# Order of the last weight fetches of an expert stage, a last down product by column quarters, and a later scan input

**Profile.** How to read it: one execution, slowest core, us unless ns; L and a number is a source line. 1 busy time by engine, 2 the same in 40 slices (tenths; PEclk the granted TensorE clock), 3 DMA queues, 4 the chain that set the end, 5 groups by cost and what they waited for, 6 DMA issues and landing times.

```text
span 887.2 us, 10179 instructions
## 1 busy us (share of the span) xinstructions
PE 773.6 (87%) x4008; PEld 379.5 (43%) x4008; DVE 400.1 (45%) x903; ACT 188.8 (21%) x465; POOL 41.6 (5%) x94
## 2 busy tenths in 40 slices
PE   6997979999989997577799999999998899777757
PEld 5553444544545443133265444445445444333312
DVE  5999999522242111011069999991315211111101
ACT  4132225311221111000130342443014111110101
POOL 4400000500000000000040000000000000000000
PEclk9999999999999999889899999999999999999888
DMA  9544112297599999999962442224795999999994
GB/s 340 237 190 190 30 71 90 95 382 313 252 367 429 428 426 423 429 428 425 422 285 96 189 190 95 95 96 182 301 420 223 385 426 426 424 428 428 428 423 198
DMA packets 26628, 259.64 MB, mean 293 GB/s; under 512 B 3280, under 2 KB 3536, under 8 KB 7120
## 3 DMA queue, kind: packets, MB, share of 16 engines
q1 hardware_dynamic: 26288, 258.85, 71.2%
q10 hardware_dynamic: 288, 0.08, 0.1%
HBM read 257.87 MB, written 1.05 MB: 292 GB/s over the span
## 4 chain that ended last, share of the span: by engine, by line
PE 44%; DMA 24%; DVE 24%; issue 4%; ACT 2%; SPq 1%; POOL 0%; DVEq 0%; POOLq 0%
DMA arena<-in_w_gate_up 16%; PE psum L1644 8%; DMA ssm_w<-in_w_down 8%; PE psum L2057 7%; PE psum L1978 6%; PE psum L2043 4%; DVE arena L1301 3%; PE psum L2073 3%; PE psum L1862 3%; PE psum L2082 2%; DVE arena L1320 2%; DVE arena L1312 2%; PE psum L1679 2%; DVE arena L1313 2%; PE psum L1810 2%
## 5 line engine op out<-in xcount | busy, mean ns | idle before, releaser
L1810 PE MATMUL psum<-ringA,hT 128*128 128x512 f32 x256 | 113.1, 594 | 0.6 <-issue 0.6
L2057 PE MATMUL psum<-ringA,arena 128*32 128x512 f32 x640 | 82.7, 657 | 29.9 <-DMA ringA<-in_w_gate_up 25.1
L1559 DVE SCALAR_TENSOR_TENSOR arena<-arena,psum 128x256 f32<-128x256 f32 x16 | 6.7, 421 | 185.3 <-ACT arena L1017 185.3
L1644 PE MATMUL psum<-ringA,arena 128*128 128x512 f32 (+1 forms) x176 | 72.5, 567 | 2.8 <-ACT arena L882 1.4
L1810 PEld LDWEIGHTS psum<-ringA,hT 128*128 128x128 f32 x256 | 47.6, 191 | 57.1 <-issue 57.1
L2043 PEld LDWEIGHTS psum<-arena 128*128 128x128 f32 x512 | 59.9, 195 | 21.1 <-issue 21.1
L2043 PE MATMUL psum<-arena 128*128 128x128 f32 x512 | 63.0, 282 | 5.3 <-issue 4.0
L2057 PE MATMUL psum<-arena 128*32 128x512 f32 x384 | 46.6, 614 | 23.7 <-DMA arena<-in_w_gate_up 20.6
L2057 PEld LDWEIGHTS psum<-ringA,arena 128*32 128x32 f32 x640 | 22.1, 116 | 88.3 <-issue 64.5
L1978 PE MATMUL psum<-ringA,hT 128*128 128x512 f32 x128 | 57.2, 597 | 1.7 <-ACT hT L970 1.2
L1571 DVE COPY arena<-psum 128x512 f32<-128x512 f32 x16 | 11.1, 691 | 93.8 <-PEq L2137 74.7
(11 more groups left out here) (243 smaller groups left out, 985.1 us busy)
## 6 DMA issues: line engine op xcount, KB each, us to landing
ringA<-in_w_gate_up SPq DMA_DIRECT2D x40, 2048.0 KB, 21.9
arena<-in_w_gate_up SPq DMA_DIRECT2D x24, 2048.0 KB, 21.4
ringA<-in_w_mixing SPq DMA_DIRECT2D x42, 1024.0 KB, 7.3
ringB<-in_w_down SPq DMA_DIRECT2D x10, 2048.0 KB, 19.8
arena<-in_w_down SPq DMA_DIRECT2D x6, 2048.0 KB, 24.3
ssm_w<-in_w_down SPq DMA_DIRECT2D x6, 1024.0 KB, 28.7
hT<-in_w_down SPq DMA_DIRECT2D x6, 1024.0 KB, 26.8
x<-in_w_down SPq DMA_DIRECT2D x4, 1024.0 KB, 18.5
```

What stands on the lines that cost most here:

```text
L1644: last = mm(dst, lhs(c), rhs(c), start=c == 0, stop=c == n - 1, **kw)
L1810: last = mm(bank(4 + g % 2), hT[:, c, tt * P:(tt + 1) * P], w[:, c, :], start=c == 0, stop=c == KC - 1)
L2057: last = mm(psum[e * SLOT:(e + 1) * SLOT, par, :], gathered[:, n, e * SLOT:(e + 1) * SLOT], half[:, e, :, c, :], start=n == 0, stop=n == K ...
```

**Starting point.**

| what | value |
|---|---|
| time, median of 3 | 887.25 us (887.14 to 887.89) |
| time of the profiled execution | 888.97 us |
| its span | 887.2 us |
| TensorE busy | 773.6 us (87%) |
| VectorE, ScalarE busy | 400.1 us (45%), 188.8 us (21%) |
| moved by DMA | 259.64 MB, mean 293 GB/s |

**Task.**

```python
for l in range(DEPTH):
    ...                                   # u = part of h @ w_in[l]
    bu = jnp.einsum('blgi,gpi->blgp', uf.astype(jnp.complex64), b_bar)
    _, states = lax.associative_scan(_scan_combine, (a, bu), axis=1)
    ...
    x = x + merged @ w_out[l]
    h = rmsnorm(x, norm_ffn_g[l])
    for e in range(N_EXPERTS):
        hidden = jax.nn.silu(t @ w_exp_gate[e]) * (t @ w_exp_up[e])
        out = out + (hidden @ w_exp_down[e]).astype(jnp.float32) * combine[:, e:e + 1]
    x = x + out
```

**Patch.** The queue fetches the last gate and up unit (number 15) behind the down units 12 and 13. TensorE does the first half of the last quad's gate and up, then the down product and the scatter of the last but one quad, then the second half; ScalarE and VectorE keep to that order. The last down unit (columns 512 to 1023) is fetched, multiplied, copied and scattered as two quarters of 256 columns, its weights laid out on the host to match. In layer two `inputs(1)` comes behind `u_proj(2)`.

```diff
@@ SyncE
-                    if k < 2:
+                    if n == NUNIT - 1:
+                        for q, loaded in enumerate((down_loaded[k], extra_loaded)):
+                            sp.dma_start(last_quarter(q), w_down_end[l, 1, :, q * 2 * D:(q + 1) * 2 * D]).then_inc(loaded, 16)
+                    elif k < 2:
...
                     if n == NUNIT - 4:
                         load_gate_up(n + 2)
-                        load_gate_up(n + 3)
                     if n > 4:
                         load_down(n)
                     load_down(n + 1)
+                    if n == NUNIT - 4:
+                        load_gate_up(n + 3)
@@ VectorE
+                def last_down_hi(q):
+                    dve.wait_ge(down_psum, upto(l, down_psum, NQUAD + 7 + 4 * q))
+                    dve.tensor_copy(down[:, 512 + q * 256:768 + q * 256], bank((3, 0)[q], 0, 256)).then_inc(down_sbuf_hi, 1)
@@ TensorE, layer two's mixing part
                     inputs(0)
+                    u_proj(2)
                     inputs(1)
-                    u_proj(2)
                     u_proj(3)
@@ TensorE, experts
+                def last_down_hi(q):
+
+                    n = NUNIT - 1
+                    if q:
+                        pe.wait_ge(extra_loaded, upto(l, extra_loaded, 64))
                     else:
+                        pe.wait_ge(down_loaded[n % UNITS_B], (use_b(l, n) + 1) * 16)
+                    quarter = last_quarter(q).rearrange("p (e c n) -> p e c n", e=QUAD, c=2)
+                    for c in range(2):
+                        for e in range(QUAD):
+                            last = mm(psum[e * SLOT:(e + 1) * SLOT, (3, 0)[q], 0:256], hiddenT[:, c, e * SLOT:(e + 1) * SLOT],
+                                      quarter[:, e, c, :], start=c == 0, stop=c == 1)
+                            if c == 1:
+                                last.then_inc(down_psum, 1)
...
                     if p == NQUAD - 2:
-                        gate_up_quad(NQUAD - 1)
+                        gate_up_quad(NQUAD - 1, (0,))
                     down_quad(p)
                     if p == 2:
                         many = crowded(pe, l)
+                scatter_quad(NQUAD - 2)
+                gate_up_quad(NQUAD - 1, (1,))
                 turn_quad(NQUAD - 1)
-                scatter_quad(NQUAD - 2)
-                for i in range(2):
-                    last_down(i)
-                    last_scatter(i)
+                last_down_lo()
+                last_down_hi(0)
+                last_scatter_lo()
+                last_down_hi(1)
+                last_scatter_hi(0)
+                last_scatter_hi(1)
```

More of the change, by code:

```diff
@@ L273, in build @@
         selT_sbuf = of_layer("selT_sbuf", 8)
-        down_psum = of_layer("down_psum", 15)
+        down_psum = of_layer("down_psum", 19)
         down_sbuf_lo = of_layer("down_sbuf_lo", 8)
-        down_sbuf_hi = of_layer("down_sbuf_hi", 8)
+        down_sbuf_hi = of_layer("down_sbuf_hi", 9)
         moe_psum = of_layer("moe_psum", 4)
-        extra_loaded = of_layer("extra_loaded", 48)
+        extra_loaded = of_layer("extra_loaded", 64)
         x_low_ready = of_layer("x_low_ready", 2)
@@ L455, in use_b, with last_quarter @@
             return l * B_USES[n % UNITS_B] + n // UNITS_B
+        def last_quarter(q):
+            k = (NUNIT - 1) % UNITS_B
+            return ringB[:, 2 * k + q, :]
         def crowded(eng, l):
@@ L1028, in _ @@
                 for p in range(NQUAD):
+                    gate_tanh(p, p % 2)
                     if p < NQUAD - 1:
-                        gate_tanh(p, p % 2)
                         gathered_out(p + 1)
                     turned(p, p % 2)
-                    if p == NQUAD - 2:
-                        gate_tanh(p + 1, (p + 1) % 2)
                     down_lo(p)
@@ L1569, in down_hi @@
                 def down_hi(p):
-                    dve.wait_ge(down_psum, upto(l, down_psum, p + 1 if p < NQUAD - 1 else NQUAD + 7))
+                    dve.wait_ge(down_psum, upto(l, down_psum, p + 1))
                     dve.tensor_copy(down[:, 512:], bank(3)).then_inc(down_sbuf_hi, 1)
+                def last_down_hi(q):
+                    dve.wait_ge(down_psum, upto(l, down_psum, NQUAD + 7 + 4 * q))
+                    dve.tensor_copy(down[:, 512 + q * 256:768 + q * 256], bank((3, 0)[q], 0, 256)).then_inc(down_sbuf_hi, 1)
                 for p in range(NQUAD):
+                    swiglu(p, p % 2)
                     if p < NQUAD - 1:
-                        swiglu(p, p % 2)
                         gathered_out(p + 1)
@@ L1581, in _ @@
                         pick(p + 2, p % 2)
-                    if p == NQUAD - 2:
-                        swiglu(p + 1, (p + 1) % 2)
-                    down_hi(p)
+                    if p < NQUAD - 1:
+                        down_hi(p)
                     if p == 2:
                         many = crowded(dve, l)
+                last_down_hi(0)
+                last_down_hi(1)
                 def shift_ranks(r):
@@ L2095, in gather_quad, with gate_up_quad @@
                     gather(p % 2, gathered_lo_psum, gathered_hi_psum, range(KC if p else KC - 2))
-                def gate_up_quad(p):
+                def gate_up_quad(p, parts=(0, 1)):
                     pe.wait_ge(gathered_lo, upto(l, gathered_lo, p + 1))
@@ L2102, in gate_up_quad @@
                         pe.wait_ge(selT_sbuf, upto(l, selT_sbuf, p - 1))
-                    for half in range(2):
+                    for half in parts:
                         n = 2 * p + half
@@ L2111, in gate_up_quad @@
                             gate_up(n % UNITS_A, half * KC // 2, p % 2, (h,)).then_inc(gate_up_free[n % UNITS_A], 1)
-                    pe.drain().then_inc(hidden_psum, 1)
+                    if parts[-1]:
+                        pe.drain().then_inc(hidden_psum, 1)
                 def turn_quad(p):
@@ L2137, in down_quad, with last_down_lo @@
                     pe.drain().then_inc(down_psum, 1)
-                def last_down(i):
+                def last_down_lo():
                     pe.wait_ge(hiddenT_sbuf, upto(l, hiddenT_sbuf, NQUAD))
-                    n = NUNIT - 2 + i
+                    n = NUNIT - 2
                     k = n % UNITS_B
-                    pe.wait_ge(down_loaded[k], (use_b(l, n) + 1) * (32 if k >= 3 else 16))
+                    pe.wait_ge(down_loaded[k], (use_b(l, n) + 1) * 32)
                     for c in range(2):
                         for e in range(QUAD):
-                            last = mm(psum[e * SLOT:(e + 1) * SLOT, 2 + i, :], hiddenT[:, c, e * SLOT:(e + 1) * SLOT],
+                            last = mm(psum[e * SLOT:(e + 1) * SLOT, 2, :], hiddenT[:, c, e * SLOT:(e + 1) * SLOT],
                                       down_unit(k, e)[:, c * 512:(c + 1) * 512], start=c == 0, stop=c == 1)
@@ L2150, in last_down, with last_scatter_lo, last_scatter_hi @@
                                 last.then_inc(down_psum, 1)
[L2152 to L2157, removed]
-                    else:
-                        pe.wait_ge(down_sbuf_hi, upto(l, down_sbuf_hi, NQUAD))
+                def last_down_hi(q):
+                    n = NUNIT - 1
+                    if q:
+                        pe.wait_ge(extra_loaded, upto(l, extra_loaded, 64))
+                    else:
+                        pe.wait_ge(down_loaded[n % UNITS_B], (use_b(l, n) + 1) * 16)
[6 more added lines that the diff above has]
+                                last.then_inc(down_psum, 1)
+                def last_scatter_lo():
+                    pe.wait_ge(selT_sbuf, upto(l, selT_sbuf, NQUAD))
+                    pe.wait_ge(down_sbuf_lo, upto(l, down_sbuf_lo, NQUAD))
                     for tt in range(TT):
-                        mm(bank(4 + 2 * tt + i), selT[:, par, tt * P:(tt + 1) * P], down[:, i * 512:(i + 1) * 512],
+                        mm(bank(4 + 2 * tt), selT[:, (NQUAD - 1) % 2, tt * P:(tt + 1) * P], down[:, 0:512],
                            start=False, stop=True).then_inc(moe_psum, 1)
+                def last_scatter_hi(q):
+                    pe.wait_ge(down_sbuf_hi, upto(l, down_sbuf_hi, NQUAD + q))
+                    for tt in range(TT):
+                        last = mm(bank(5 + 2 * tt, q * 256, (q + 1) * 256), selT[:, (NQUAD - 1) % 2, tt * P:(tt + 1) * P],
+                                  down[:, 512 + q * 256:768 + q * 256], start=False, stop=q == 1)
+                        if q:
+                            last.then_inc(moe_psum, 1)
                 gather_quad(0)
@@ L2255, in laid_out @@
     split = lambda w: w.reshape(DEPTH * NQUAD, QUAD, P, 2, D).transpose(0, 3, 2, 1, 4)
+    end = a["w_exp_down"].reshape(DEPTH, NE, P, 2, D)[:, NE - QUAD:]
     chunks = lambda w: split(w).reshape(DEPTH * NQUAD, 2, P, QUAD, 2, 2, DE).transpose(0, 1, 2, 4, 3, 5, 6)
@@ L2262, in laid_out @@
         "w_gate_up": gate_up.reshape(DEPTH * NQUAD, 2, P, -1),
```

(3 more changed lines are left out.)

**Effect.** The edit saved 0.52% of the run time.

The changed kernel takes 883.27 us (median of 20 runs, 882.18 to 884.84); the kernel before took 887.36 us in the same series (20 runs, 884.87 to 895.97). The ratio is 0.9948, with a 95% interval of 0.9934 to 0.9962: 4.1 us, or 0.5%, faster. The forecast was 877.3 us, 10 us faster, with a range from 875.0 to 881.0.

A forecast was written before the change was run, and what follows sets the result against it. At both layers' ends the weight stream was taken to bound the kernel first, then a TensorE tail behind it. The forecast was 887.25 - 10.2 (tails) - 0.5 (scan inputs) + 0.7 (allowance) = 877.3 us, range 875.0 to 881.0.

The forecast's parts named there:

- the places of the new tail: End of layer two: down units at about 849.8 and 854.6 us, last down's first half from 869.4, end at about 877.9.
- the 1.0 and 2.0 of the sum: Work behind the last quarter's landing at 874.3 us: a quarter down 1.0 us, two quarter scatters 1.0 us each.
- 5.1 us earlier: End of layer two: last scatter ends at about 877.9 us instead of 882.98, a gain of 5.1 us.
- nothing in layer two's start holds it back by more than some tenths: Boundary of the layers: layer one's 5.1 us gain passes through layer two's start, less some tenths of a us at most.
- twice 5.1: Both layers' ends: the same tail closes each, so the gain counts twice, 10.2 us in all.
- The later second scan inputs: Layer two's scan: TensorE spared about 1.3 us, but VectorE waited only 0.60 us there, so at most 0.5 us gained.
- The clock, my way to the other side: New tail of both layers at 1.2 GHz: some 6 us added to each, about 889 us; slower given 0.04.
- The allowance of 0.7 us: Added to the forecast time: 0.7 us for layer two's weights landing just in time and for a slower clock.

**Why the prediction was right in direction and wrong in size.**

**The outcome's main cause.** The time fell by 4.1 us (887.36 to 883.27, forecast 877.3 with 875.0 to 881.0) mainly because the last layer's tail is shorter, by about 2.9 us; what the same tail saves in the first layer is, in the traces, used up at the start of the second. With the new tail in layer two alone the kernel took 884.68 us, 2.9 us less than before (ratio 0.9958, 0.9936 to 0.9979), with it in layer one alone 886.38 us (0.9984, 0.9954 to 1.0013), against 887.59 before. These two gains, 2.9 and 1.2 us, add up to the whole, so the times do not exclude that layer one brings 1.2 us, and the traces do not show where it would come from. In them the first layer's last x copy is 2.4 us earlier, the skip of the scan's first outputs in layer two (VectorE's input times a gain, added to a product of TensorE), 60 us later, starts at 507.12 us against 507.17, and the first gather of layer two's experts at 685.05 against 685.09. One rival was not tried: the mean granted clock was 0.966 over the executions of the kernel before, 0.968 to 0.969 with either tail alone and 0.972 in the changed kernel, and part of the gain may be that.

**The tail of layer two: the places of the new tail were right.** I held that the two down units of the last but one quad would start at 849.8 and 854.6 us, that the last down's first half would start at 869.4, and that TensorE would end at 877.9. The trace has 849.29, 854.17, 869.02 and 877.34. The quarters did their part: one quarter down took 1.07 us and the two quarter scatters 1.94 us together, the 1.0 and 2.0 of the sum.

**The failing step: "5.1 us earlier. The same tail closes layer one, and nothing in layer two's start holds it back by more than some tenths, so twice 5.1".** It failed in three terms.

First, the 5.1 us itself was too large. It is the distance to the end of one execution of the kernel before, in which the old tail ran partly at the low level of the clock (0.50 to 0.57 from 859.6 to 869.3 us) and which took 1.7 us more than the median. With the new tail in layer one alone the old tail of layer two ran at 1.00 behind the landing of the last but one quad's weights, and it took 16.0 us from there to TensorE's end instead of 18.5 (its down product 1.92 us instead of 3.64). With the first gather at the same time and clock (685.01 and 685.05 us), TensorE ended at 880.21 us with the old tail of layer two and at 877.34 with the new one: 2.9 us. The clock is not always at 1.00 there: in a third execution with the old tail, that of the kernel before with 40 added instructions, the same product took 3.60 us.

Second, layer one's end moved by 2.4 us in this pair of traces, not 5.1. The last quarter landed 4.0 us behind the first there (TensorE started on them at 438.39 and 442.41 us, with a wait of 1.04 us before the second), where the stream's rate gives 2.4; in layer two no wait for it is seen. What holds it back was not tried; more transfers stand behind it in layer one, and such a wait is seen in four of the seven traces with this tail whose TensorE starts undelayed. The last x copy lies between 444.89 and 446.31 us in those seven and at 447.40 and 446.68 us in two kernels with the old tail, so 2.4 us is nearer the upper end of what layer one wins.

Third, what was won at layer one's end was used up at layer two's start, from two sides. On VectorE and GpSimd: the scan's first outputs need work of GpSimd that begins when its weights land, and they land at 454.7 us before and 454.9 after whatever layer one's end does, with the same bytes ahead of them in the queue. GpSimd then works for 8 to 10 us, VectorE's operations beside it are slow, and the first scan starts at 465.5 and 466.2 us. In the changed kernel it is this chain that sets the skip of the first outputs, which waits for nothing of TensorE. With the new tail in layer two alone VectorE took up the first inputs 2.35 us sooner than in the changed kernel (455.13 against 457.48), and the first scan started only 0.2 us sooner (465.98).

On TensorE: before the change it went from the transposes into the first projection without a pause; now it stood still for 2.31 us after three matmul records. This is instruction fetch, by four findings. The kernel before, with 40 already satisfied waits added at TensorE's start and nothing else changed, got the same pause (2.21 us) in the same place. 256 more instructions in the changed kernel, one whole transfer by my estimate, left it in place (2.53 us). With TensorE's jump over the overflow code (for an expert with more than 32 tokens) taken out (and the scan's output weights fetched earlier) it was gone. And in all eight traces that have it TensorE goes on 2.4 to 2.7 us after a transfer of 16 KB of instructions starts. The new tail is 40 instructions longer, which moves the landing place of the jump within such a transfer. The Trainium skill says of this, in "Runtime: NRT & Kernel Launch", section "Instruction fetch mechanics", that instructions are fetched in blocks of 16 KB, 256 of them, while the one before runs, and that a taken branch out of the resident blocks forces a fetch before execution goes on; the transfers of 16 KB and the pause behind the jump agree. What remained of the projection then ran at a clock of 0.73 (21 records in 6.38 us; 4.69 us in the kernel with the new tail in layer one alone, at 1.00).

**Taking one of the two away does not give the gain back.** With 144 instructions added where TensorE waits for weights, the pause moved ahead of the transposes (2.81 us) and the time was 884.35 us. With most of the first projection's weights left unfetched, the scan's output weights landed at 451.4 us and the first scan started at 463.4, but then TensorE, with its pause of 3.00 us, was late by 1.92 us at the skip, and the time was 883.04 us. With the jump out and the scan's output weights fetched earlier there was no pause, yet the time was 885.82 us: GpSimd now ran into VectorE's chain of small operations ahead of the scan, four of which took 0.97 to 1.01 us instead of 0.16 on 128x2 elements, TensorE waited 3.86 us for their result, and it was TensorE that was late by 1.99 us at the skip. The Trainium skill's page "SBUF — State Buffer", section "Who interferes with whom", has VectorE's second port pair shared with GpSimd under an exclusive lock; the operations on VectorE that end when one of GpSimd does agree with it. What the pause alone costs the changed kernel, with GpSimd's work left where it is, was not tried and stays open (the kernel before with 40 added instructions became 5 us slower, but lost 2.0 us of them ahead of the pause); so is how much of the 2.4 us would then arrive.

**The later second scan inputs: not told apart from nothing.** I gave them at most 0.5 us. With them put back the kernel took 883.92 us, 0.65 us more at the middle and within the scatter of either. VectorE's wait of 0.60 us at the skip is gone in the changed kernel's trace, and with the inputs put back a wait of 1.91 us stood there in the one profiled execution, the slowest of twelve.

**The clock, my way to the other side, did not come.** In the changed kernel the slow stretch fell on the down product of the last but one quad (0.55 between 854.1 and 857.7 us), off the path, and the last 8.4 us ran at 1.00. Before, it lay on the path (0.50 to 0.57 from 859.6 to 869.3), and so it made the forecast gain too large instead. The allowance of 0.7 us for weights of layer two that now land just in time and for a slower clock stood against a loss of most or all of what layer one wins.

**What to carry to other kernels.**

A gain that is measured against the end of one trace holds what the clock did in that trace: compare the trace's time with the median, and read the same pieces in a second execution. A saving at the end of one stage counts only as far as the next stage's start can move: list what starts there by its own clock (weights at their place in the queue, an engine that is set off by a landing, instruction pages behind a jump) before multiplying a saving by the number of layers. The last layer's tail has nothing behind it and pays. A change that adds instructions moves all code behind it in its instruction pages, so look for an idle stretch without a releaser shortly behind a jump.

**What was not expected of the hardware.**

- Forty added instructions that wait for nothing, at TensorE's start, cost 5 us (892.06 against 886.97 us, ratio 1.0038, 1.0015 to 1.0060), and 96 in the changed kernel some 10 us (894.21 us, ratio 1.0057 against 0.9948).
- From the first transpose behind the jump to the end of the pause in the projection it took 4.8 us (450.04 to 454.83), 5.4 us (445.24 to 450.62) and 5.6 us (446.55 to 452.14) in three kernels. The transfer of 16 KB that ends the pause takes only 1.1 us (from between 448.1 and 448.2 us in the changed kernel), and TensorE goes on some 1.4 us after its end; the weight stream filled the DMA engines at the time (share 1.0).
- GpSimd's multiplications slowed VectorE's operations on 128x2 elements sixfold (0.16 to 0.97 us), so that with GpSimd's inputs fetched earlier and the jump taken out TensorE came 1.3 us later to the skip of the scan's first outputs (508.38 against 507.12 us), and the time was 885.82 us against 883.27.
